# Single-bank waits, reordered splits and squares, and paired output tiles in a two-part transformer kernel

### Which function is being tuned?

```python
# first block, per layer
x = x + 0.5 * swiglu(rmsnorm(x), w_ffn1_in, w_ffn1_out)
h = rmsnorm(x); proj = h @ w_in          # retention 4 x 128, forgetting attention 8 x 64, two gates
x = x + (sigmoid(gr) * (silu(rg) * norm(retention)) @ w_o_ret
         + sigmoid(gf) * fox @ w_o_fox) @ w_out
x = x + 0.5 * swiglu(rmsnorm(x), w_ffn2_in, w_ffn2_out)
# second block ("hybrid"), per layer
h = rmsnorm(x) @ w_in
y = [sliding_window(..), gated_conv(..), latent_attention(..), stick_breaking(..)]   # 4 groups of 256
y = groupwise_rmsnorm(y) * silu(gate)
x = x + rmsnorm(y @ w_out) * g_post
```

### Which lines change?

On TensorE: a panel waits for its own bank only, a first score for the first head's key only; the last fill of a hybrid layer but one (12) goes ahead of the last stick-breaking values; the last two output tiles of the second half run side by side; the next layer's transposes go to other places. On ScalarE and VectorE: some splits and the squares change places with what stood next to them.

```diff
 # PE, retention, first head, and the gate panels ahead of it
                     if first:
+                        pe.wait_ge(*rg.at(l * RH + RH - 2, "T"))
+                    col_panel(bank[0][:], at)
+                    if first:
                         pe.wait_ge(*rg.at(l * RH + RH - 1, "T"))
-                    col_panel(bank[0][:], at)
-                    if not first:
+                    else:
                         ret_turn(it - 1)
...
-                    pe.wait_ge(*rg.before(l * RH + h - h % 2))
+                    if h >= 2:
+                        pe.wait_ge(*rg.at(l * RH + h - 2, "T"))
                     col_panel(bank[h % 2][:], p0 + AT_RG + h)
 # PE, forgetting attention: scores of head 0 of a pair
+                    pe.wait_ge(*fx_q.at(it, "KB"))
                     fox_scores(it, 1)
...
-                        pe.wait_ge(*fx_q.at(it + 1, "KB"))
+                        pe.wait_ge(*fx_q.at(it + 1, "KA"))
                         fox_scores(it + 1, 0)
...
-                pe.wait_ge(*fx_q.at(l * pairs, "KB"))
+                pe.wait_ge(*fx_q.at(l * pairs, "KA"))
 # PE, hybrid: latent keys
-                    mm3(bank[h][:], (ukv, slice(h * M_NOPE, h * M_NOPE + P)), ckh[:], ckl[:], True, True)
+                    last = mm3(bank[h][:], (ukv, slice(h * M_NOPE, h * M_NOPE + P)), ckh[:], ckl[:], True, True)
+                last.then_inc(nope_pe.sem, 1)
 # PE, hybrid: last stick-breaking head
-                        pe.wait_ge(*gate_in.at(m * KD + KD - 3, "G"))
+                        pe.wait_ge(*sb_dve.at(m * BH + 2, "T"))
                         for t in range(TT):
-                            last = pe.matmul(bank[7][:, t:t + 1], cgs[:, t * P:(t + 1) * P], ones[:, 0:1],
+                            last = pe.matmul(bank[4][:, t:t + 1], cgs[:, t * P:(t + 1) * P], ones[:, 0:1],
                                              start=True, stop=True)
                         last.then_inc(gn_pe.sem, 1)
+                        fill(m, 12)
...
-                fill(m, 12)
                 pe.wait_ge(*sb_dve.at(m * BH + BH - 1, "T"))
+                pe.wait_ge(*gn.at(m, "C"))
                 turn(y_swa, 0)
 # PE, hybrid: second output half, and the next layer's first panels
-                for t in range(TT):
+                for group in (0,), (1,), (2, 3):
...
-                        last = by_token(bank[OUT_BANKS[1][t]][:], t, k, ygh, ygl, at, c, j == 0, j == KD - 1)
+                        for t in group:
+                            last = by_token(bank[OUT_BANKS[1][t]][:], t, k, ygh, ygl, at, c, j == 0, j == KD - 1)
+                            if t < TT - 1 and j == KD - 1:
+                                last.then_inc(out_pe.sem, 1)
                         if t == TT - 1 and j % 2 == 1:
                             last.then_inc(panel_done, 1)
-                        if m < DEPTH - 1 and t >= 2 and j == KD // 2 - 1:
-                            turn_next(t - 2)
-                    if t < TT - 1:
-                        last.then_inc(out_pe.sem, 1)
+                        if m < DEPTH - 1 and t == TT - 1 and j in (1, 5):
+                            turn_next(j // 4)
...
-                for t, tiles, turned in ((0, first, 2), (1, first, None), (0, rest, None), (1, rest, 3),
-                                         (2, range(KD), None), (3, range(KD), None)):
+                for t, tiles, turned in ((0, first, None), (1, first, None), (0, rest, None), (1, rest, 2),
+                                         (2, range(KD), 3), (3, range(KD), None)):
 # ACT: latent keys, stick-breaking heads, gates, border
-                act.wait_ge(panel_done, (q0 + BT_UKV).done())
+                act.wait_ge(*nope_pe.at(m, "N"))
...
+                    act.wait_ge(*sb_dve.at(it, "T"))
+                    act.activation(lsg[:, h % 2, :], lsg[:, h % 2, :], ACT.Exp).then_inc(sb_act.sem, 1)
+                    if h < BH - 1:
+                        ahead(BT_GATE + 3 + h)
                     if h == 0:
                         ...
                         group_squares(y_swa, 0)
-                    if h < BH - 1:
-                        ahead(BT_GATE + 3 + h)
-                    act.wait_ge(*sb_dve.at(it, "T"))
-                    act.activation(lsg[:, h % 2, :], lsg[:, h % 2, :], ACT.Exp).then_inc(sb_act.sem, 1)
...
-                ahead(BT_GATE + KD - 2, 2)
                 for d in range(KD):
                     ...Silu of gate d...
-                    if d == 3:
+                    if d == 1:
                         gate_hi(0)
                         gate_hi(1)
+                    elif d == 5:
+                        ahead(BT_GATE + KD - 2)
+                    elif d == 6:
+                        ahead(BT_GATE + KD - 1)
...
                 next_std(1)
+                ahead(BT_WOUT + 5, 2)
+                next_high(1)
                 out_std(2)
-                next_high(1)
-                ahead(BT_WOUT + 5)
+                out_std(3)
+                ahead(BT_WOUT + 7, 2)
                 next_std(2)
-                ahead(BT_WOUT + 6)
-                out_std(3)
                 next_high(2)
-                ahead(BT_WOUT + 7)
                 next_std(3)
-                ahead(BT_WOUT + 8)
                 next_high(3)
 # DVE: rotation of the latent queries, gates, border
-                ahead(BT_UQ)
+                    if h == 1:
+                        ahead(BT_UQ)
...
-                    ahead(BT_GATE + g)
+                    if g < KD - 2:
+                        ahead(BT_GATE + g)
...
                 group_scaled(y_mla, 1)
+                gate_load(KD - 2)
...
                 diagonal(diag, ginv[:, 3, :], gn)
-                gate_load(KD - 2)
...
                     gated(j)
+                    if j in (2, 3):
+                        ahead(BT_GATE + KD - 4 + j)
...
                 next_normed(1)
+                ahead(BT_WOUT + 5, 2)
+                next_low(1)
                 residual(2)
-                next_low(1)
-                ahead(BT_WOUT + 5)
+                ahead(BT_WOUT + 7, 2)
                 next_normed(2)
-                ahead(BT_WOUT + 6)
                 residual(3)
                 next_low(2)
-                ahead(BT_WOUT + 7)
                 next_normed(3)
-                ahead(BT_WOUT + 8)
                 next_low(3)
```

More of the change, by code:

```diff
@@ L400, in build @@
         mla_act = Steps(sem("mla_q_act"), *[f"{w}{h}" for h in range(MH) for w in "PVW"])
+        nope_pe = Steps(sem("mla_keys_pe"), "N")
         kv = Steps(sem("mla_kv_dve"), "V0", "V1", "KS", "KC", "KM", "KR")
@@ L882, in fill @@
                         swa_dve.at(m * SWH + SWH - 1, "E"), gate_in.at(gate0 + 2, "G"), gate_in.at(gate0 + 3, "G"),
-                        gate_in.at(gate0 + 4, "G"), gn.at(m, "C"), sb_act.at(m * BH + BH - 1, "O"))
+                        gate_in.at(gate0 + 4, "G"), gate_in.at(gate0 + 5, "G"), sb_act.at(m * BH + BH - 1, "O"))
                 pe.wait_ge(*free[c])
@@ L1089, in turn_next @@
                     last.then_inc(next_tr.sem, 1)
-                for t in range(TT):
+                for group in (0,), (1,), (2, 3):
                     for j, k in enumerate(READY):
                         at, c = w0 + KD // 2 + j // 2, slice(j % 2 * S, (j % 2 + 1) * S)
-                        if t == 0 and j % 2 == 0:
+                        if group == (0,) and j % 2 == 0:
                             panel_ready(at)
-                        last = by_token(bank[OUT_BANKS[1][t]][:], t, k, ygh, ygl, at, c, j == 0, j == KD - 1)
+                        for t in group:
+                            last = by_token(bank[OUT_BANKS[1][t]][:], t, k, ygh, ygl, at, c, j == 0, j == KD - 1)
+                            if t < TT - 1 and j == KD - 1:
+                                last.then_inc(out_pe.sem, 1)
                         if t == TT - 1 and j % 2 == 1:
                             last.then_inc(panel_done, 1)
-                        if m < DEPTH - 1 and t >= 2 and j == KD // 2 - 1:
-                            turn_next(t - 2)
-                    if t < TT - 1:
-                        last.then_inc(out_pe.sem, 1)
+                        if m < DEPTH - 1 and t == TT - 1 and j in (1, 5):
+                            turn_next(j // 4)
                 if m == DEPTH - 1:
@@ L2174, in hybrid @@
                 dve.wait_ge(*gn_pe.at(m, "COL"))
-                dve.tensor_copy(gsum[:, 3, :], bank[7][:, 0:TT]).then_inc(gn.sem, 1)
+                dve.tensor_copy(gsum[:, 3, :], bank[4][:, 0:TT]).then_inc(gn.sem, 1)
                 def group_scaled(y, i):
```

### What did one profiled run look like?

The page is one execution under the profiler, slowest core; times in us unless marked ns, Lnnn a source line. Parts: engine busy times, 40 slices in busy tenths (PEclk is TensorE's granted clock), DMA queues, the critical chain, the costliest instruction groups (busy, mean ns, idle before and its releaser), DMA issues.

```text
span 2925.9 us, 35738 instructions
## 1 busy us (share of the span) xinstructions
PE 2886.0 (99%) x13370; PEld 2366.1 (81%) x13370; DVE 1426.3 (49%) x2068; ACT 987.3 (34%) x1546; POOL 0.2 (0%) x4
## 2 busy tenths in 40 slices
PE   9999999999999999999999999999999999999998
PEld 7888888778888888888887878888888877787777
DVE  5444345555554425444254655554433654455455
ACT  4223223333332222233223333332322345544354
POOL 0000000000000000000000000000000000000000
PEclk9999999999999999999999999999999999899999
DMA  4232232112232332322332211223232211132112
GB/s 147 98 100 101 86 119 80 65 51 86 87 102 99 100 101 81 107 95 92 108 113 85 80 51 65 94 94 100 94 102 89 96 58 51 37 99 84 48 44 72
DMA packets 69212, 253.11 MB, mean 87 GB/s; under 512 B 7680, under 2 KB 7808, under 8 KB 68864
## 3 DMA queue, kind: packets, MB, share of 16 engines
q1 hardware_dynamic: 67824, 246.45, 25.3%
q10 hardware_dynamic: 1296, 5.37, 0.5%
HBM read 249.69 MB, written 2.10 MB: 86 GB/s over the span
## 4 chain that ended last, share of the span: by engine, by line
PE 95%; DVE 2%; ACT 2%; issue 1%; DMA 0%; SPq 0%; DVEq 0%; ACTq 0%
PE bank L504 26%; PE bank L506 25%; PE bank L505 25%; PE bank L670 1%; PE bank L680 1%; PE bank L617 1%; PE bank L619 1%; PE bank L618 1%; PE bank L1059 1%; PE bank L1061 1%; PE bank L1060 1%; PE bank L860 1%; PE bank L846 1%; PE bank L871 1%; PE bank L737 1%
## 5 line engine op out<-in xcount | busy, mean ns | idle before, releaser
L504 PE MATMUL bank<-xh,wh 128*128 128x512 f32 x2384 | 941.1, 395 | 6.5 <-DVE start_l L2299 2.0
L506 PE MATMUL bank<-xh,wl 128*128 128x512 f32 x2384 | 930.9, 390 | 0.0
L505 PE MATMUL bank<-xl,wh 128*128 128x512 f32 x2384 | 930.6, 390 | 0.0
L1634 DVE TENSOR_TENSOR wl<-raw,wh 128x1024 fp32r<-128x1024 f32 x460 | 561.0, 1221 | 312.2 <-ACT wh L1172 308.8
L1172 ACT ACTIVATE wh<-raw 128x1024 fp32r<-128x1024 f32 x460 | 482.9, 1052 | 400.5 <-PE bank L506 234.6
L504 PEld LDWEIGHTS bank<-xh,wh 128*128 128x128 f32 x2384 | 449.4, 189 | 103.7 <-issue 5.5
L506 PEld LDWEIGHTS bank<-xh,wl 128*128 128x128 f32 x2384 | 449.1, 188 | 94.6
L505 PEld LDWEIGHTS bank<-xl,wh 128*128 128x128 f32 x2384 | 449.4, 188 | 92.8 <-issue 1.7
L504 PE MATMUL bank<-uh,wh 128*128 (+1 forms) x704 | 274.0, 389 | 0.0
L505 PE MATMUL bank<-ul,wh 128*128 (+1 forms) x704 | 273.9, 389 | 0.0
L506 PE MATMUL bank<-uh,wl 128*128 (+1 forms) x704 | 273.9, 389 | 0.0
(11 more groups left out here) (396 smaller groups left out, 2803.0 us busy)
## 6 DMA issues: line engine op xcount, KB each, us to landing
raw<-stream SPq DMA_DIRECT2D x460, 512.0 KB, 3.2
x<-x_t SPq DMA_DIRECT2D x4, 512.0 KB, 7.6
dec<-decay ACTq DMA_DIRECT2D x2, 1024.0 KB, 6.7
out<-x SPq DMA_DIRECT2D x4, 512.0 KB, 2.6
rp<-rope ACTq DMA_DIRECT2D x2, 512.0 KB, 7.8
g_post<-rows ACTq DMA_DIRECT2D x2, 512.0 KB, 3.6
cst<-const SPq DMA_DIRECT2D x1, 708.5 KB, 10.3
ffraw<-ff_w ACTq DMA_DIRECT2D x2, 316.0 KB, 9.7
```

What stands on the lines that cost most here:

```text
L504: pe.matmul(o, wh[:, s, c], rhs_h, start=first, stop=False)
L505: pe.matmul(o, wh[:, s, c], rhs_l, start=False, stop=False)
L506: return pe.matmul(o, wl[:, s, c], rhs_h, start=False, stop=last)
L1634: dve.tensor_tensor(wl[:, at.slot, :], raw[:, at.raw, :], wh[:, at.slot, :].bitcast(F32), ALU.subtract).then_inc(split_lo, 1)
```

### What were the times without the change?

| | |
|---|---|
| median of three runs | 2929.7 us |
| the profiled execution's own time | 2927.72 us |
| its span in the trace | 2925.9 us |
| TensorE matmul busy | 2886.0 us (99%) |
| VectorE / ScalarE busy | 1426.3 us (49%) / 987.3 us (34%) |
| granted TensorE clock, mean | 0.994 |
| chain that ended last | PE 95%, DVE 2%, ACT 2%, issue 1% |
| one `low` split, L1634 (VectorE), mean | 1221 ns |
| one `high` split, L1172 (ScalarE), mean | 1052 ns |

### Faster or slower?

Change in run time: -1.0%.

The changed kernel takes 2904.9 us (median of four runs, 2900.35 to 2906.59) against 2932.0 us for the kernel before, measured beside it. The ratio is 0.9898, 95% interval 0.9881 to 0.9916: 1.0% faster, some 27 us, where 10 us were forecast. The profiled executions differ by the same 27.3 us (spans 2925.9 and 2898.6 us).

What follows compares the result with a forecast made beforehand. The prediction took TensorE, busy for 99% of the span, to bound the kernel. About 20 us won less 10.3 us coming back gave 10 us, so 2919.5 us, faster by 0.35%, with a range of 2912 to 2926 us.

Steps and rivals of the forecast that it cites:

- only idle time can be won: Whole kernel: TensorE is busy for 99% of the span and no matmul goes away, so gains come from idle time alone.
- Taking back the whole 7.3 us: Ahead of the stick-breaking values: the wait for the exponential, 7.3 us, goes entirely.
- Taking back 3.2 us at the gate and first retention panels: Gate and first retention panels: of waits of 1.7 and 1.6 us for banks, 3.2 us are won.
- Taking back 2.5 us at the first forgetting scores: First forgetting scores: dropping the second head's key saves perhaps 2.5 us of a 6.1 us wait.
- the latent keys and their panel: Latent keys and their panel: the change wins some 2 us there.
- Taking back 4.8 us of waits for low splits at the border: Border between the hybrid layers: 4.8 us of waits for low splits go, since the panels come free sooner.
- giving back 3.9 us: Border: transposes of tiles 2 and 3 directly ahead of their matmuls expose 1.95 us each, 3.9 us in all.
- A tail longer by 2.4 us: End of the last layer: tile 2's residual queues ahead of the last one, putting 2.4 us behind the end.
- Giving back 4 us at the output projection: From last values to gated operand: the moved fill no longer covers this chain, costing 2 us a layer, 4 in all.

### Why was the prediction wrong?

It named the right side and nearly the right idle time, and missed the time by 15 us and its range by 7 us (range 2912 to 2926, measured 2904.9). The step that failed is its premise that, with TensorE busy for 99% of the span, only idle time can be won, and with it the price of a wait. The forecast counted the 7.3 us of idle time ahead of the stick-breaking values as 7.3 us and the clock as nothing, when TensorE's clock fell to half behind these waits and the matmuls that followed took longer for 6.8 to 10.2 us. What came off beside the waits was matmul time: TensorE's busy time fell by 16.3 us (2886.0 to 2869.7) with the same 13,370 matmuls.

- The main cause of the measured gain, and of all of it beyond the forecast, is this clock: some 15 of the 27 us. In the kernel before, the granted clock was 0.50 for 10.2, 6.8 and 6.8 us behind three of the four waits for the exponential (1.4 and 2.3 us long), for 3.4 us at the border between the two hybrid layers and for 3.4 us at the start: 30.7 us at half clock, some 15.4 us lost, of which 11.9 us behind the values. In the trace after, it is full until the last matmul is done. With unused matmuls put into the waits of the kernel before, and nothing else changed, it took 2918.9 instead of 2932.6 us, 13.7 us less. With the stick-breaking and gate part of the change alone it took 2914.5 us, 18.1 us less. With one fill put back behind the last values the changed kernel took 2912.8 instead of 2904.9 us: 4.5 us of idle time came back, 2.0 us at the output projection went, and the clock fell behind both waits again.
- The Trainium skill, "TensorE: Matmul & The Clock Gate", section "What's actually happening", states that the clock has two levels, 1.2 and 2.4 GHz. The stretches of 0.50 beside those of 1.00 agree. The Trainium skill, same page, section "HAM oscillation — how this bites in real kernels", tells of waits between bursts of matmuls that put the next burst back to the lower level. The three falls behind the values agree, though the waits ahead of them are shorter than those told of there; behind the fourth wait (1.37 us, ending at 2814.77) the clock stayed at 1.00.
- The profile before showed it. A mean clock of 0.994 over 2925.9 us is some 18 us short of full speed (2.4 us of that behind the last matmul, where it costs nothing), and of the 40 slices, where 9 stands for 90% or more, the one with the first layer's stick-breaking heads has an 8. The forecast set the 0.994 down and priced nothing by it.

```profile
PEclk9999999999999999999999999999999999899999
```

- Taking back the whole 7.3 us by running the exponential first and covering the last head with a fill: this was right, 0.0 us is left.
- Taking back 3.2 us at the gate and first retention panels, by waiting for fewer banks: mis-sized. The 1.7 and 1.6 us are gone, but the retention scores wait for the rotated key, which VectorE makes at the same pace as before: their wait grew from 1.0 to 3.2 us. About 1.1 us net remain.
- Taking back 2.5 us at the first forgetting scores, by waiting for one key instead of two: 3.9 us, from 6.1 to 2.2.
- Taking back "some 2 us" at the latent keys and their panel: 2.0 us. The waits of 4.1 us (panel) and 1.4 us (key copies) became 3.5 us for VectorE's eviction of the queries, the next thing in its queue.
- Taking back 4.8 us of waits for low splits at the border, and giving back 3.9 us since tiles 2 and 3 are turned directly ahead of their own matmuls: measured 4.8 to 0.4 us for splits, and 4.0 us new.
- A tail longer by 2.4 us since tile 2 ends with tile 3: 2.1 us, from 7.0 to 9.1 us behind the last matmul. With the border and the end put back the kernel took 2901.9 us, 3 us less than with them, within the spread.
- Giving back 4 us at the output projection, for the fill that no longer covers the chain to the gated operand: mis-sized, 2.0 us in all, of which 1.0 us is the second low half that queues behind a split and 1.0 us a split that came late.

The waits and the tail together came to 11.2 us (13.3 less 2.1) against the 10 us forecast. That these two agree so nearly is in part luck: the gate panels gave 2.1 us less than counted, the forgetting scores 1.4 us more, the output projection cost 2.0 us less, and 0.5 us is the start. The other 16 us of the gain are the clock, by the estimate of 15.4 us.

### What carries over to other kernels?

Where TensorE is the bound, read the granted clock of the stretch behind each wait before pricing the wait: here taking out 7.3 us of idle time, with what came back at the output projection, was worth 18.1 us. If a wait can't be removed, matmuls put into it can be worth doing for the clock alone: 26 unused ones in each of two layers made the kernel before 13.7 us faster. And follow a wait that is taken away to the next result that TensorE needs: of 3.3 us at the gate panels only 1.1 were kept.

### What did the runs show of the hardware?

- Ahead of the falls at the stick-breaking values TensorE stood idle for only 1.4 or 2.3 us. The clock then stayed at 0.50 for 6.8 to 10.2 us, although TensorE was busy without a gap.
- It did not fall behind each: of the two waits of 1.4 us in the kernel before, one (ending at 2489.01) has 0.50 behind it and the other (2814.77) 1.00. The two border waits of 2.01 us in the trace of the changed kernel have no fall behind them. Its four runs had mean clocks of 0.996 to 0.999, so some falls come and go between executions, by some microseconds.
- It also fell elsewhere. In the trace with the waits filled it was at 0.50 for 3.4 us near 566 us, behind a wait of 1.9 us, and near 2351 us, behind one of 2.0 us; the kernel before has the same two waits (1.9 and 2.1 us), and its trace has no fall there. It also fell once (2763 to 2771, 0.57, with the waits filled) where the trace lists no wait in the 20 us before. What decides whether it falls was not tried.
